# Output products of a state-space step ordered by form instead of head by head

### Which function is being tuned?

```python
def ssd_chunked(x, dt, A, B, C, h0):
    ...
    scores = jnp.einsum('bclhn,bcshn->bhcls', Cc, Bc) * decay
    y_diag = jnp.einsum('bhcls,bcshp->bclhp', scores, xdt)
    decay_to_end = jnp.exp(a_cum[..., -1:] - a_cum)
    chunk_states = jnp.einsum('bclhn,bhcl,bclhp->bchpn', Bc, decay_to_end, xdt)
    chunk_decay = jnp.exp(a_cum[..., -1])

    def carry_state(h, inp):
        s, d = inp
        return h * d[..., None, None] + s, h

    h_final, h_start = lax.scan(carry_state, h0.astype(f32),
                                (jnp.moveaxis(chunk_states, 1, 0), jnp.moveaxis(chunk_decay, 2, 0)))
    h_start = jnp.moveaxis(h_start, 0, 1)
    y_off = jnp.einsum('bclhn,bchpn,bhcl->bclhp', Cc, h_start, jnp.exp(a_cum))
    y = (y_diag + y_off).reshape(b, L, H, P).astype(x.dtype)
```

### What does the change do?

The four mixing products of a step are issued first, head by head, and then the four state products, in the order of heads 0, 3, 2, 1. The places that they write, their operands and the number of products are the same; each place is still opened by its mixing product and closed by its state product.

```diff
@@ -1177,11 +1177,15 @@
                 pe.wait_ge(cts_ready, 2 * (s + 1))
                 if s >= 2:
                     pe.wait_ge(y_added, 2 * (s - 1))
+
+                def dst(hd):
+                    return ps[64 * (hd % 2):64 * (hd % 2) + 64, banks[hd // 2], 0:P]
+
                 for hd in range(4):
-                    lo, gl = 64 * (hd % 2), 64 * (hd // 2)
-                    dst = ps[lo:lo + 64, banks[hd // 2], 0:P]
-                    pe.matmul(dst, xtok[:, t, 64 * hd:64 * hd + 64], mm[:, s % 2, hd, :], start=True, stop=False)
-                    pe.matmul(dst, state[gl:gl + 64, t // 4, dr, hd % 2, :], cts[gl:gl + 64, s % 2, hd % 2, :], start=False, stop=True)
+                    pe.matmul(dst(hd), xtok[:, t, 64 * hd:64 * hd + 64], mm[:, s % 2, hd, :], start=True, stop=False)
+                for hd in (0, 3, 2, 1):
+                    gl = 64 * (hd // 2)
+                    pe.matmul(dst(hd), state[gl:gl + 64, t // 4, dr, hd % 2, :], cts[gl:gl + 64, s % 2, hd % 2, :], start=False, stop=True)
                 pe.matmul(ps[:, state_bank, 0:256], xtok[:, t, 256:384], xw[:, s % 2].rearrange("p a b -> p (a b)"),
                           start=True, stop=True).then_inc(y_done, 1)
```

### What does the profiler show before the change?

One profiled execution on the slowest core, in us unless ns is written; L12 is line 12 of the kernel. 1 busy time (PEld: TensorE's weight loads), 2 busy tenths in 40 slices (PEclk: granted clock), 3 DMA queues, 4 the chain that ended last, 5 costly groups with the idle time before them and its releaser, 6 DMA issues. The chain is left out here.

```text
span 3407.2 us, 41661 instructions
## 1 busy us (share of the span) xinstructions
PE 2928.2 (86%) x16356; PEld 2235.6 (66%) x16356; DVE 2119.8 (62%) x2562; ACT 1533.5 (45%) x1550; POOL 417.3 (12%) x150
## 2 busy tenths in 40 slices
PE   6797786799994999999588977867999859999994
PEld 3695554499992666666338955545999736666663
DVE  7324668733335889898473256776334359989893
ACT  5311444322222677777362124433222237777772
POOL 0001000100001133333000010000000002343410
PEclk9898887799996999999898989768999969999997
DMA  8221001022214999999562110010222069999994
GB/s 340 83 75 47 1 1 33 2 78 78 75 38 178 343 387 385 387 387 386 203 248 83 50 47 1 1 33 23 73 78 72 25 245 370 387 388 386 388 379 168
DMA packets 325209, 592.20 MB, mean 174 GB/s; under 512 B 9409, under 2 KB 88257, under 8 KB 324673
## 3 DMA queue, kind: packets, MB, share of 16 engines
q1 hardware_dynamic: 318912, 569.14, 45.5%
q0 software_dynamic: 6144, 20.98, 2.7%
HBM read 564.79 MB, written 25.30 MB: 173 GB/s over the span
## 5 line engine op out<-in xcount | busy, mean ns | idle before, releaser
L1898 DVE TENSOR_TENSOR w_lo<-expert_raw,w_hi 128x2048 fp32r<-128x2048 f32 x384 | 867.8, 2286 | 88.5 <-ACT w_hi L1848 87.9
L1848 ACT ACTIVATE w_hi<-expert_raw 128x2048 fp32r<-128x2048 f32 x384 | 736.6, 1920 | 336.7 <-PE ps L1804 278.1
L1802 PE MATMUL ps<-w_hi,xe_hi 128*80 128x512 f32 x1024 | 408.0, 398 | 11.4 <-DVE xe_lo L1903 11.4
L1803 PE MATMUL ps<-w_lo,xe_hi 128*80 128x512 f32 x1024 | 404.6, 395 | 0.0
L1804 PE MATMUL ps<-w_hi,xe_lo 128*80 128x512 f32 x1024 | 400.6, 391 | 0.0
L1386 PE MATMUL ps<-merge_h_hi,merge_w_hi 128*128 128x320 f32 x1024 | 319.2, 312 | 25.8 <-DVE merge_h_lo L1484 24.4
L1387 PE MATMUL ps<-merge_h_lo,merge_w_hi 128*128 128x320 f32 x1024 | 318.6, 311 | 0.0
L1388 PE MATMUL ps<-merge_h_hi,merge_w_lo 128*128 128x320 f32 x1024 | 318.6, 311 | 0.0
L1770 POOL DMA_INDIRECT h<-tok_rows,rows x32 | 265.9, 8310 | 287.5 <-DMA sum_rows<-h,rows 182.4
L534 PE MATMUL ps<-in_h_hi,in_w_hi 128*128 128x320 f32 x640 | 199.7, 312 | 41.1 <-DVE in_h_lo L586 41.1
L1802 PEld LDWEIGHTS ps<-w_hi,xe_hi 128*80 128x80 f32 x1024 | 152.4, 149 | 92.5 <-DVE xe_lo L1903 11.8
(11 more groups left out here) (292 smaller groups left out, 5499.5 us busy)
## 6 DMA issues: line engine op xcount, KB each, us to landing
expert_raw<-in_exp_w_gate SPq DMA_DIRECT2D x64, 2048.0 KB, 10.8
expert_raw<-in_exp_w_up SPq DMA_DIRECT2D x64, 2048.0 KB, 10.1
expert_raw<-in_exp_w_down SPq DMA_DIRECT2D x64, 2048.0 KB, 11.1
mod_raw<-in_mod_w SPq DMA_DIRECT2D x28, 2048.0 KB, 12.3
merge_raw<-in_w_in SPq DMA_DIRECT2D x32, 1024.0 KB, 5.3
in_raw<-in_w_mix SPq DMA_DIRECT2D x20, 1024.0 KB, 5.3
merge_raw<-in_w_branch SPq DMA_DIRECT2D x32, 256.0 KB, 5.5
merge_raw<-in_w_out SPq DMA_DIRECT2D x8, 1024.0 KB, 5.0
```

What stands on the lines that cost most here:

```text
L1802: pe.matmul(ps[0:SLOTS, bank, :], hi[:, k, :], whi[:, s, w, :], start=(k == 0), stop=False)
L1803: pe.matmul(ps[0:SLOTS, bank, :], hi[:, k, :], wlo[:, s, w, :], start=False, stop=False)
L1848: act.activation(whi[:, (2 * i + kh) % SPLIT], raw[:, i % RAW, KH * kh:KH * kh + KH], ACT.Copy).then_inc(hi_ready, 1)
L1898: v.tensor_tensor(wlo[:, s], raw[:, i % RAW, KH * kh:KH * kh + KH], whi[:, s].bitcast(F32), ALU.subtract).then_inc(lo_ready, 1)
```

### How fast was the old version?

| | |
|---|---|
| median of 3 runs | 3409.9 us (3405.96 to 3421.91) |
| profiled execution, its own time | 3408.99 us |
| its span | 3407.2 us |
| TensorE matmul busy | 2928.2 us (86%) |
| VectorE busy | 2119.8 us (62%) |
| mixing products, line 1183 (mean 317 ns) | 37.2 us busy, 160 records |
| state products, line 1184 (mean 314 ns) | 36.9 us busy, 160 records |
| granted TensorE clock, 604 to 612 us | 0.50 |
| granted TensorE clock, 628 to 636 us | 1.00 |

### What happened to the run time?

The edit hardly moved the run time (-0.39%).

| | before | after |
|---|---|---|
| median | 3407.82 us (13 runs, 3403.43 to 3421.91) | 3397.47 us (13 runs, 3381.41 to 3400.83) |
| profiled execution, its span | 3407.2 us | 3392.4 us |
| ten steps, from VectorE's start on the decays of the second step to the end of its last state update, layer one | 54.31 us | 49.76 us |
| the same, layer two | 54.31 us | 49.74 us |
| TensorE matmul busy | 2928.2 us | 2887.8 us |

The ratio of after to before is 0.9961, 95% interval 0.9950 to 0.9972: faster by 0.4%. The medians differ by 10.35 us, 0.3%, which lies within this interval. The ten steps of the two layers are 9.1 us shorter (54.31 - 49.76 + 54.31 - 49.74).

The account below looks back on a forecast made before the run. In the state-space stage most TensorE savings were taken as off the path, since TensorE waits for VectorE's mixing. Per layer 1.5 + 1.5 + 0.6 + 1.5 = 5.1 us, about 10 over two layers: 3400 us, 3391 to 3410.

Parts of the forecast that it names:

- The total, 10 us: State-space stage, two layers: 5.1 us saved per layer, about 10 us in all, so 3400 us.
- Products of one form follow at 0.26 us, 0.8 us saved per step, up to 1.3 if separate halves overlap: TensorE at full clock, each state-space step: output products 0.26 us apart instead of 0.36, saving 0.8 us, 1.3 with overlap.
- With full overlap of halves the sum reaches 17 us: State-space stage, both layers: if products on separate array halves fully overlap, the saving is 17 us instead of about 10.
- First step 1.5 us per layer: First step of a layer, at half clock, where VectorE waits 3.50 us for the outputs: 1.5 us saved.
- Last three steps 1.5 us: Last three of ten steps in a layer: savings of 0.3, 0.3 and 0.9 us, at the last VectorE waits 2.19 us.
- Second step 0.6 us: Second step of a layer: some 0.6 us more saved, after the first step's 1.5 us at half clock.
- Three steady steps 1.5 us, GpSimd partly out of the way: Three steps per layer where GpSimd's c_scaled falls on VectorE's mixing: outputs ending 0.8 us earlier save 0.5 us each.
- The clock may stay at half and make the time 3424 us: State-space loop: less busy TensorE may stay at half clock, outputs and decays 6.3 us against 5.56, ending near 3424 us.

### Why was the prediction right in sum, and where its steps missed?

Main cause: the kernel is 0.4% faster (ratio 0.9961) because the outputs that VectorE waits for in the first and the last two of ten steps end earlier. A change of form between products costs TensorE time and keeps them from running side by side; with one change instead of seven the eight products of a step take 0.97 us instead of 2.89 at full clock. With the new order in those three steps alone the kernel already had ratio 0.9975, and its ten steps kept 4.18 of the 4.55 us that the full change saves per layer.

- **The total, 10 us: right.** The medians differ by 10.35 us and the ten steps by 9.1 us over both layers. The interval of the ratio allows more (9.5 to 17 us); what is beyond the steps was not traced to the change. The sum, 5.1 us per layer against 4.55 measured, held because its terms erred to both sides, and that was luck.
- **"Products of one form follow at 0.26 us, 0.8 us saved per step, up to 1.3 if separate halves overlap": right in kind, too small.** Eight products fell from 2.89 to 0.97 us at full clock, so 1.92 us were saved. They do overlap: two mixing products start within 0.01 us, four state products within 0.02, and the four take 0.38 us where one alone took 0.36. One after another they would take some 2.0 us by an estimate from the starts (each group of eight records at 0.16 us for the first, six times 0.11, and 0.20 to the next form), so about 0.85 us are the forecast 0.8 and about 1.1 the overlap, for which the forecast had added 0.5. Neighbours in the order need not lie on different halves for it: with neighbours put on the same half the groups still took 0.60 and 0.38 us. What prevents it is the change of form: with five changes instead of one, the same eight products took 2.17 us. The Trainium skill's page "TensorEngine Tiling (Array Packing)", section "Key Properties", says that changing the tiling mode drains TensorE; the trace agrees, with 0.36 us for each run of one form that holds one or two products.
- **"With full overlap of halves the sum reaches 17 us": wrong.** The overlap came, and the ten steps gave 9.1 us over both layers, since most of what it saved was not on the path.
- **"First step 1.5 us per layer": too small by half.** It was 3.25. This step runs at half clock, where the products fell from 4.93 to 1.69 us, and VectorE's wait for them from 3.50 to 0.25.
- **"Last three steps 1.5 us": a little too large.** They gave 1.05: -0.01, 0.48 and 0.58 us. The last two now run at half clock, which they did not before, and that took back part of the saving.
- **"Second step 0.6 us": wrong sign.** It became 0.36 us longer, since there the outputs' earlier end moved GpSimd's multiplication onto the mixing, which took 1.96 us instead of 1.13.
- **"Three steady steps 1.5 us, GpSimd partly out of the way": right there, wrong in that it ended there.** The fourth to the sixth step gave 1.61. But the seventh step, free of the collision before, got one and lost 0.86, and the third lost 0.14, as GpSimd now ran beside a small VectorE operation that took 0.30 us instead of 0.15. Steps 2 to 8 together gave only 0.24. That the collision is real was shown by freeing GpSimd with a third buffer for its output, so that it need not wait for the latest outputs: in the old order the mixing beside it went from 1.97 to 1.13 us and the steady steps from 5.56 to 4.87, in the new order the loop from 49.76 to 48.03. The Trainium skill's page "SBUF — State Buffer", section "SBUF: two separate sides", says that a VectorE operation with two inputs in SBUF and a GpSimd operation that reads SBUF take the shared port in turns; the traces agree, with 1.97 against 1.13 us.
- **"The clock may stay at half and make the time 3424 us": it fell, and cost little.** After the change the clock fell to half in several steps and stayed there at the end. At half clock a step's outputs and decays now take 4.5 us (602.46 to 607.00), less than the 4.87 of a steady step without a collision, so TensorE still waits for VectorE. What the lower clock took back lies in the last two steps, and in later starts of GpSimd. The feared case did appear with the forms mixed (five changes of form): at full clock the products were off the path, at half clock too dear, with steps of 6.57 us, and 3422.75 us in one execution.

So most of TensorE's saving (1.92 us in each of 20 steps is 38 us at full clock) went into waiting for VectorE: its wait for the mixing in a steady step grew from 1.09 to 2.32 us. What became time is what VectorE had waited for.

### What carries over to other kernels?

Order small products of different array forms into runs of one form: a change of form costs time, and within a run products on separate parts of the array start together. Price it from the trace, by the time from the start of one run to the start of the next: here 0.36 us for one product, 0.38 for four state products. Then look for the steps in which another engine waits for the result; here three steps of ten held nearly all of the gain. And when a change leaves TensorE idle for part of a loop, as here (busy 4.51 of 8 us, with the clock at half in later steps), check what its work costs at half clock against the loop's next limit: here 4.5 us against 4.87 was safe, about 6.5 was not.

### What was not expected of the hardware?

- A run of one form cost 0.36 us at full clock with one product or two, 0.38 with four state products and 0.59 with four mixing products: in a run the state products start four at a time and the mixing products two at a time, whichever of two orders of the heads was used.
- Faster work elsewhere can end with a slower TensorE: with GpSimd freed by a third buffer, in the old order, the clock was at half in the last two steps, which then took 5.31 and 6.09 us instead of 3.56 and 3.52. Just ahead, TensorE had waited 1.45 us for the mixing. In the kernel before TensorE was at half clock earlier, from 639.77 to 643.24 us, and at full clock again in the last three steps; why it fell when it did was not tested.
- The second and the seventh step show that an earlier end can be worse than a late one: in the changed kernel GpSimd's work beside `seg` took 1.34 to 1.51 us and left `seg` at 1.12, with 0.14 to 0.32 us lost by a small operation behind it; beside the mixing it took 1.48 to 1.78 us and cost the mixing up to 0.83.
